# Another order of TensorE's work in the first stage and around the first pair of heads

## The edit

In the first stage, a unit's bf16 products come after all 12 float32r products of its 6 tiles, except in the last unit of each half. In the attention, TensorE's order for pair 0 is written out: pair 1's first key half is projected ahead of pair 0's scores, the second ahead of its first turn, and the second group's scores come ahead of the second turn. ScalarE and VectorE follow with pair 1's first key half.

```diff
--- before.py
+++ after.py
@@ -505,16 +505,20 @@
                         mm = pe.matmul(psum[:, 6, WIN // 2 + 2 * t:WIN // 2 + 2 * t + 2], total[:, t * P:(t + 1) * P],
                                        ones[:, :2], start=True, stop=True)
                     mm.then_inc(win_spread, 1)
+                last = k == KT - 1
                 for t in range(TOKT):
                     if half and k == 0:
                         pe.wait_ge(v_out_done, t + 1)
                     tok = slice(t * P, (t + 1) * P)
-                    out = psum[:, t, :]
-                    pe.matmul(out, gx[:, 0, k, tok], w_hi[s][:, :BANK], start=k == 0, stop=False)
-                    pe.matmul(out, gx[:, 1, k, tok], w_hi[s][:, :BANK], start=False, stop=False)
-                    mm = pe.matmul(out, gx_b[:, k, tok], w_lo[s][:, :BANK], start=False, stop=k == KT - 1)
-                    if k == KT - 1 and t < TOKT - 1:
-                        mm.then_inc(v_mm, 1)
+                    for part in range(2):
+                        pe.matmul(psum[:, t, :], gx[:, part, k, tok], w_hi[s][:, :BANK], start=k == 0 and part == 0,
+                                  stop=False)
+                    if last:
+                        mm = pe.matmul(psum[:, t, :], gx_b[:, k, tok], w_lo[s][:, :BANK], start=False, stop=True)
+                        if t < TOKT - 1:
+                            mm.then_inc(v_mm, 1)
+                for t in range(0 if last else TOKT):
+                    mm = pe.matmul(psum[:, t, :], gx_b[:, k, t * P:(t + 1) * P], w_lo[s][:, :BANK], start=False, stop=False)
                 mm.then_inc(unit_used, 1)
 
     def sqrt_table(act):
@@ -700,11 +704,20 @@
     def attention_pe(pe):
         for r in range(3):
             proj_pe(pe, 0, r)
-        for p in range(PAIRS):
+        proj_pe(pe, 1, 0)
+        scores_pe(pe, 0)
+        proj_pe(pe, 1, 1)
+        turn_pe(pe, 0)
+        scores_pe(pe, 1)
+        turn_pe(pe, 1)
+        proj_pe(pe, 1, 2)
+        weigh_pe(pe, 0)
+        turn_pe(pe, 2)
+        turn_pe(pe, 3)
+        for p in range(1, PAIRS):
             more = p + 1 < PAIRS
             scores_pe(pe, 2 * p)
-            if p:
-                weigh_pe(pe, 2 * p - 1)
+            weigh_pe(pe, 2 * p - 1)
             if more:
                 proj_pe(pe, p + 1, 0)
             else:
@@ -769,13 +782,14 @@
         cache_high(act, 0)
         for r in range(3):
             proj_high(act, 0, r)
+        proj_high(act, 1, 0)
         for p in range(PAIRS):
             more = p + 1 < PAIRS
             if p:
                 attended(act, p - 1)
             exponentials(act, 4 * p)
             exponentials(act, 4 * p + 1)
-            if more:
+            if more and p:
                 proj_high(act, p + 1, 0)
             copy_turned(act, 4 * p)
             if more:
@@ -833,12 +847,13 @@
             proj_stage(dve, 0, r)
             proj_low(dve, 0, r)
         dve.wait_ge(mask_in, 64)
+        proj_stage(dve, 1, 0)
         for p in range(PAIRS):
             more = p + 1 < PAIRS
             maxima(dve, 4 * p)
             maxima(dve, 4 * p + 1)
             normalise(dve, 4 * p)
-            if more:
+            if more and p:
                 proj_stage(dve, p + 1, 0)
             normalise(dve, 4 * p + 1)
             if more:
```

## The computation

```python
def layer0_attention(x, g, w_qkv, table, w_o):         # D = 1024, 16 heads of 64
    h = x * rsqrt(mean(x * x) + eps) * g
    q, k, v = split(h @ w_qkv, 3)
    # for each chunk of 64 queries: its own 64 keys and the 512 before them
    s = q_c @ k_c.T * 64 ** -0.5 + rel_bias(table, distance)
    p = softmax(where(valid, s, -1e30))
    return x + concat_heads(p @ v_c) @ w_o
```

## Where the time went without the edit

| | |
|---|---|
| median of 3 runs | 597.55 us (596.24 to 615.85) |
| profiled execution | 595.09 us, span 593.0 us (the slowest of 8 cores: 576.5 to 593.0) |
| busy, share of the span | TensorE 571.3 us (96%), VectorE 443.5 (75%), ScalarE 377.0 (64%), GpSimd 164.1 (28%) |
| DMA | 115.89 MB, mean 195 GB/s |
| first stage, 50 to 80 us | TensorE busy 10.00 of each 10 us, VectorE 2.08, 1.38 and 2.45 |
| pair 0, 90 to 100 and 100 to 110 us | TensorE busy 8.19 and 10.00 us, VectorE 7.05 and 7.96, ScalarE 5.79 and 5.63 |
| chain of waits | TensorE 90%, VectorE 4%, DMA 3%, ScalarE 2% of the span |

### Its profile

One profiled execution on the slowest core, in us unless ns is written; L12 is line 12 of the kernel. 1 busy time (PEld: TensorE's weight loads), 2 busy tenths in 40 slices (PEclk: granted clock), 3 DMA queues, 4 the chain that ended last, 5 costly groups with the idle time before them and its releaser, 6 DMA issues.

```text
span 593.0 us, 11854 instructions; the slowest of 8 cores (576.5 to 593.0 us)
## 1 busy us (share of the span) xinstructions
PE 571.3 (96%) x4390; PEld 496.8 (84%) x4390; DVE 443.5 (75%) x841; ACT 377.0 (64%) x767; POOL 164.1 (28%) x262
## 2 busy tenths in 40 slices
PE   5999999999999999999999999999799999999995
PEld 3565577888888878989999999999689999999994
DVE  5752137887878865789999996737867798889792
ACT  6641245555655545779788875725848597778681
POOL 0230001122211230005877772010000056666300
PEclk9999999999999999999999999999999888888887
DMA  8581422243332448654959596489789989888911
GB/s 243 160 238 59 133 102 72 81 129 111 96 96 87 130 157 266 222 170 149 327 177 320 195 294 223 136 265 316 241 262 327 299 240 285 256 281 269 301 62 39
DMA packets 35113, 115.89 MB, mean 195 GB/s; under 512 B 4688, under 2 KB 5872, under 8 KB 34928
## 3 DMA queue, kind: packets, MB, share of 16 engines
q1 hardware_dynamic: 31168, 102.46, 54.3%
q0 software_dynamic: 3696, 12.52, 7.0%
q10 hardware_dynamic: 192, 0.15, 0.1%
HBM read 113.20 MB, written 1.92 MB: 194 GB/s over the span
## 4 chain that ended last, share of the span: by engine, by line
PE 90%; DVE 4%; DMA 3%; ACT 2%; issue 1%; DVEq 0%
PE psum L1167 15%; PE psum L867 11%; PE psum L465 10%; PE psum L1172 8%; PE psum L871 5%; PE psum L1158 5%; PE psum L467 4%; PE psum L514 4%; PE psum L515 4%; PE psum L513 3%; PE psum L636 3%; PE psum L657 3%; PE psum L689 3%; PE psum L674 3%; PE psum L1424 3%; DMA b_raw<-in_w_g 2%
## 5 line engine op out<-in xcount | busy, mean ns | idle before, releaser
L309 DVE TENSOR_TENSOR a_lo<-a_raw,a_hi 128x1024 bf16<-128x1024 f32 (+1 forms) x47 | 49.2, 1049 | 42.6 <-ACT a_hi L304 42.6
L1167 PE MATMUL psum<-h_hl,b_hi 128*128 128x392 f32 (+1 forms) x376 | 73.9, 340 | 0.6 <-DVE h_hl L952 0.5
L1273 POOL TENSOR_TENSOR conv_t<-conv_t,fromhist 128x4 f32<-128x4 f32 x44 | 36.6, 832 | 114.4 <-ACT conv_t L1237 113.6
L304 ACT ACTIVATE a_hi<-a_raw 128x1024 fp32r<-128x1024 f32 (+1 forms) x47 | 42.6, 909 | 37.7 <-PE psum L515 30.5
L465 PE MATMUL psum<-gx,a_hi 128*128 128x384 f32 (+1 forms) x384 | 65.1, 321 | 0.0
L309 DVE TENSOR_TENSOR b_lo<-b_raw,b_hi 128x1024 bf16<-128x1024 f32 (+1 forms) x50 | 62.3, 1265 | 2.7 <-ACT b_hi L304 2.7
L1167 PEld LDWEIGHTS psum<-h_hl,b_hi 128*128 128x128 f32 x376 | 61.0, 203 | 1.7 <-DVE h_hl L952 1.6
L465 PEld LDWEIGHTS psum<-gx,a_hi 128*128 128x128 f32 x384 | 58.9, 189 | 4.2 <-issue 3.3
L1305 DVE SCALAR_TENSOR_TENSOR conv_t<-psum,taps,conv_t 128x194 f32<-128x194 f32 (+1 forms) x176 | 55.5, 375 | 0.5 <-POOL conv_t L1273 0.4
L304 ACT ACTIVATE b_hi<-b_raw 128x1024 fp32r<-128x1024 f32 (+1 forms) x50 | 50.4, 1034 | 3.3 <-DMA b_raw<-in_w_g 3.3
L513 PE MATMUL psum<-a_hi,gx 128*128 128x512 f32 x90 | 52.1, 579 | 0.0
(11 more groups left out here) (222 smaller groups left out, 1323.2 us busy)
## 6 DMA issues: line engine op xcount, KB each, us to landing
b_raw<-in_w_up SPq DMA_DIRECT2D x49, 512.0 KB, 7.4
a_raw<-in_w_up SPq DMA_DIRECT2D x24, 512.0 KB, 7.6
b_raw<-in_w_down SPq DMA_DIRECT2D x18, 512.0 KB, 6.5
a_raw<-in_w_kq SPq DMA_DIRECT2D x16, 512.0 KB, 3.4
extra_raw<-in_w_up SPq DMA_DIRECT2D x15, 512.0 KB, 6.5
b_raw<-in_w_g SPq DMA_DIRECT2D x13, 512.0 KB, 10.8
a_raw<-in_w_down SPq DMA_DIRECT2D x10, 512.0 KB, 5.8
a_raw<-in_w_v SPq DMA_DIRECT2D x16, 256.0 KB, 5.2
```

The costliest lines, as they stand in the source:

```text
L304: act.activation(w_hi[s][:, :width], w_raw[r][:, :width], ACT.Copy).then_inc(hi_made, 1)
L309: engine.tensor_tensor(w_lo[s][:, :width], w_raw[r][:, :width], w_hi[s][:, :width], ALU.subtract)\
L1167: pe.matmul(out[:, :2 * n], w[k][0], source.hl[:, k, :, :], start=k == 0, stop=False, skip_group_check=True)
L1273: pool.tensor_tensor(t, t, fromhist[:, self.layer, 2 * j:2 * j + 2, :], ALU.add).then_inc(up_hist, 1)
```

## Measured

The kernel now needs 1.3% more time.

The changed kernel took 604.42 us (median of 6 runs, 599.1 to 617.57), the kernel before 596.77 us beside it (594.83 to 615.85). The ratio is 1.0131, with a 95% interval of 1.0109 to 1.0153: slower by more than the measurement is uncertain, and outside the predicted range. The first ratio rests on two of the changed kernel's six executions (604.21 and 604.64 us), and the medians of the repeat and of the experiments leave out executions in which some core's mean granted clock was under 0.93, which come to the kernel before as well, and one of the repeat, of 585.59 us, in which every core's was over 0.98, as in no other. The profiled execution of the changed kernel is the fastest of its six, 5 us under their median.

The account below looks back on a forecast made before the run. TensorE was taken to bound the whole stretch touched. The terms -1.6 - 0.8 + 2.0 + 0.9 summed to +0.5 us, so no change: predicted 598.0 us, range 594.5 to 601.0.

Parts of the forecast that it names:

- The first stage: Products sorted by type in the first stage: 0.02 us less for each of 78 triples, 1.6 us gained.
- The first wait: TensorE's 1.24 us wait for the split query part ahead of pair 0's scores: some 0.8 us of it goes.
- The new wait: Ahead of pair 1's query projection, until VectorE stages its second key half behind weight split and cached keys: about 2.0 us.
- The knock-on: Ahead of the last turn, as the second maxima start late too: another 0.9 us of wait, an estimate.
- The sum for pair 0: Pair 0's terms on TensorE: -0.8 for the first wait, +2.0 for the new wait, +0.9 ahead of the last turn.
- Within 2%: Whole kernel: time stays within 2% of the kernel before, chance 0.97; faster by over 2% 0.01.
- The one slowdown that the forecast named: VectorE stays behind in all later pairs, 1.5 us each, near 610 us; slower by over 2% had chance 0.02.

Follow-up runs that it names:

- the repeat: The changed kernel, unaltered, measured once more beside the kernel before: 600.26 us against 596.21 us, ratio 1.007 (1.004 to 1.009).

## Review

### Why the prediction was wrong

**The main cause.** The changed kernel took 604.42 us against 596.77, and 600.26 against 596.21 when both were measured again. The change pulls a key half's projection, 4.1 us of TensorE's work, out of pair 0's softmax and puts it ahead. That turned a hidden chain on ScalarE and VectorE into a wait of 2.05 us ahead of pair 1's query projection, and on some cores TensorE's clock fell to half behind that wait. With pair 0's order alone the kernel was 3.6 us slower than before; with the first stage's order alone it was 1.4 us faster. At full clock pair 0 takes 2.6 us more on TensorE, and that is the larger part of the 3.6. With products run inside the wait, so that the delay stayed and the clock did not fall there, the whole change cost 1.8 us in place of the repeat's 4.0.

**The first stage: right in kind, too large.** The forecast took 1.6 us off, 0.02 us for each of 78 triples of products. Its own figures, 0.69 less 0.674 us, give 0.016 us and 1.2 us; the rest came of rounding. The trace shows 4.08 us for a unit of six triples in place of 4.16, which is 1.0 us over 13 units. With that order alone the kernel took 594.76 against 596.21 us.

**The first wait: right.** The forecast said that 0.8 us of the 1.24 us ahead of the scores would go. It became 0.54 us, ahead of the key half that was moved there, 0.7 less.

**The new wait: right in place and size, half right in cause.** It was forecast at 2.0 us and is 2.05. The forecast took the weight split to be only in the way of the staging. It is the split of the very weights that the query projection needs: with the staging of the second key half moved ahead of it, a wait of 1.16 us stayed, ended by those weights.

**The knock-on: right in time, smaller as a wait.** A delay of 0.9 us ahead of the last turn was forecast, as an estimate. From the query projection to the next pair's scores 5.89 us pass at full clock in place of 5.10, 0.8 more, and 0.54 us of it shows as a wait.

**The sum for pair 0: a little low.** It was forecast at -0.8 + 2.0 + 0.9 = +2.1 us. On cores at full clock pair 0, from its query projection to the next pair's scores, takes 25.00 us in place of 22.39, +2.6. With the first stage's -1.0 that makes +1.6 us, where the forecast had +0.5. This alone would have stayed inside the range.

**The step that failed: "a wait of about 2.0 us appears", priced at its own length, with nothing for the clock.** The wait, two turns and one small set of scores leave TensorE thinly used: 2.88 us busy of the 5 us from 100 to 105, on core 4. There the clock went from 1.00 to 0.50, and the products behind the wait ran at 1.2 GHz until about 110 us: 8.15 us for work that took 5.89 on core 1. Over three profiled executions with that wait, the clock fell on 8 of 24 cores and cost each of them 0.7 to 2.3 us. The forecast priced one core, and the metric is the slowest of eight. So +1.6 us became +2.3 to +3.9 us on the cores that are hit, and 4.0 us was measured in the repeat. The Trainium skill, in "TensorE: Matmul & The Clock Gate", Part 1, says that the half rate is the default and that activity releases it; the granted clock of 0.50 behind a thin stretch, and its absence once eight products filled the wait, agree with that.

**How much of the loss the clock is.** By estimate, between 1.0 and 2.4 us. With pair 0's order alone 3.6 us were measured and the delay is 2.6, which leaves 1.0; of the repeat's 4.0 us, +1.6 is delay less the first stage's gain, which leaves 2.4. The core that was hit hardest need not be the slowest. In the profiled execution core 4 lost 2.2 us to the clock in pair 0 and ended at 596.2 us; core 2 lost nothing there and ended at 596.6, since a later piece of work, which begins near 419 us, took it 19.3 us and core 4 only 16.1. At that place TensorE waits 1.0 to 2.7 us on each core of the kernel before too, and on four of its 8 cores products ran at half clock behind the wait.

**The chances.** "Within 2%" was right, at a ratio of 1.013, but the forecast of no change and the range, 594.5 to 601.0 us, were not. The one slowdown that the forecast named was VectorE staying behind in all later pairs, near 610 us. It did not come: from 120 to 200 us TensorE was busy for all 80 us on every core, as before. Nothing in the forecast allowed for the clock.

**What stays open.** The first measurement says +7.6 us by the medians, the repeat says +4.0. Over the four of its six executions under 617 us, the first measurement's median is 602.62 us. In the two that came out at 604.2 and 604.6 us, the slowest core had a mean granted clock of 0.940 and 0.939, and the others of the same execution 0.945 to 0.955; the lowest in the repeat's five was 0.942. Which stretch cost those cores their clock was not traced, so some 3.6 us of the first measurement are not explained. It is also open why a wait of 2.49 us ahead of the first turn, in a kernel with both the weights' split and the staging moved ahead, let no clock fall in pair 0 on any of 8 cores, and whether the products run inside the wait also kept the clock up at the later place, near 425 us, where in that kernel's profile it fell on none of 8 cores.

### What to carry to other kernels

Work of the bottleneck engine that stands between the steps of a softmax is the cover of the other engines' chain. Before moving it ahead to fill one wait, add up what is left as cover for each later step, and look for what each later step itself needs from that chain (its weights as well as its bank). Price a new wait of TensorE at more than its length: look at how thinly TensorE is used around it, count what half a clock would cost the work behind it, and take the slowest of the cores, not the typical one. Then look for other places where the clock falls already in the kernel as it is, since the slowest core adds them all up.

### What the runs showed of the hardware

- Behind a stretch with 2.88 us of TensorE work in 5 us, 2.05 us of it one wait, the granted clock went to 0.50 on a third of the cores (8 of 24); the other cores, with the same instructions and the same waits to 0.04 us, kept 1.00.
- The kernel before has such a place too, near 425 us: on four of its 8 cores the same products took 13.4 us in place of 11.8.
- Eight products of 512 columns without any use, 2.09 us on TensorE, left the kernel 1.8 us above the kernel before, where without them it was 4.0 us above.
- Apart from the clock the cores are very even: pair 0 took 22.37 to 22.41 us on the 8 cores of the kernel before, at starts that lie up to 2.4 us apart.
- Sorting float32r and bf16 products of 512 columns by type saved 0.014 us for each triple (0.693 to 0.680 us).
